# Sparse attention heads: factors moved to the end of their own step, the even head's transposes and their copies moved forward

**Profiler page.** One profiled execution on the slowest core, in us unless ns is written; L12 is line 12 of the kernel. 1 busy time (PEld: TensorE's weight loads), 2 busy tenths in 40 slices (PEclk: granted clock), 3 DMA queues, 4 the chain that ended last, 5 costly groups with the idle time before them and its releaser, 6 DMA issues.

```text
span 2692.2 us, 32057 instructions
## 1 busy us (share of the span) xinstructions
PE 2627.0 (98%) x13106; PEld 2142.9 (80%) x13106; DVE 1403.9 (52%) x2074; ACT 1009.4 (37%) x1561; POOL 184.9 (7%) x167
## 2 busy tenths in 40 slices
PE   7999999999999999999999999989999999999998
PEld 5888788888786667888888888878878888888887
DVE  6688577774435645555444544244424455544432
ACT  3677422222346754222323232232224553322221
POOL 0000100000104531000110000000000000000000
PEclk8999999999999999999999999999999999999999
DMA  7433245565211002333332233322222222233331
GB/s 286 147 126 111 76 167 183 175 207 155 95 65 34 25 16 79 95 103 98 100 98 86 94 94 102 94 79 96 100 84 97 79 71 94 86 95 103 96 95 58
DMA packets 78754, 278.86 MB, mean 104 GB/s; under 512 B 8704, under 2 KB 11008, under 8 KB 78224
## 3 DMA queue, kind: packets, MB, share of 16 engines
q1 hardware_dynamic: 78608, 276.82, 31.7%
HBM read 274.69 MB, written 2.10 MB: 103 GB/s over the span
## 4 chain that ended last, share of the span: by engine, by line
PE 93%; DVE 4%; ACT 2%; issue 1%; DMA 0%; SPq 0%; DVEq 0%; ACTq 0%
PE bank L543 27%; PE bank L545 27%; PE bank L544 27%; PE bank L611 1%; PE bank L612 1%; PE bank L613 1%; PE bank L859 1%; PE bank L886 1%; DVE w_lo L1639 1%; PE bank L486 1%; ACT w_hi L1091 1%; PE bank L904 1%; DVE h_lo_f L1731 1%; DVE nsa_probs L2048 0%; DVE nsa_probs L2026 0%
## 5 line engine op out<-in xcount | busy, mean ns | idle before, releaser
L543 PE MATMUL bank<-h_hi,w_hi 128*128 128x512 f32 (+1 forms) x2288 | 882.3, 386 | 22.0 <-ACT nsa_probs_t L1397 7.6
L545 PE MATMUL bank<-h_hi,w_lo 128*128 128x512 f32 (+1 forms) x2288 | 871.4, 381 | 0.0
L544 PE MATMUL bank<-h_lo,w_hi 128*128 128x512 f32 (+1 forms) x2288 | 871.3, 381 | 0.0
L1639 DVE TENSOR_TENSOR w_lo<-raw,w_hi 128x1024 fp32r<-128x1024 f32 (+2 forms) x430 | 521.3, 1226 | 476.2 <-ACT w_hi L1091 476.0
L1091 ACT ACTIVATE w_hi<-raw 128x1024 fp32r<-128x1024 f32 (+2 forms) x430 | 435.1, 1032 | 389.3 <-PE bank L545 334.3
L543 PEld LDWEIGHTS bank<-h_hi,w_hi 128*128 128x128 f32 x2288 | 433.0, 189 | 111.3 <-ACT nsa_probs_t L1397 10.9
L545 PEld LDWEIGHTS bank<-h_hi,w_lo 128*128 128x128 f32 x2288 | 432.8, 189 | 82.4
L544 PEld LDWEIGHTS bank<-h_lo,w_hi 128*128 128x128 f32 x2288 | 433.2, 189 | 80.8 <-issue 0.7
L543 PE MATMUL bank<-mid_hi,w_hi 128*128 128x512 f32 (+1 forms) x770 | 290.3, 377 | 0.0
L544 PE MATMUL bank<-mid_lo,w_hi 128*128 128x512 f32 (+1 forms) x770 | 289.4, 376 | 0.0
L545 PE MATMUL bank<-mid_hi,w_lo 128*128 128x512 f32 (+1 forms) x770 | 289.4, 376 | 0.0
(11 more groups left out here) (334 smaller groups left out, 2697.1 us busy)
## 6 DMA issues: line engine op xcount, KB each, us to landing
raw<-in_up SPq DMA_DIRECT2D x88, 512.0 KB, 3.5
raw<-in_bup SPq DMA_DIRECT2D x88, 512.0 KB, 3.4
raw<-in_ada SPq DMA_DIRECT2D x80, 512.0 KB, 4.5
raw<-in_down SPq DMA_DIRECT2D x32, 512.0 KB, 3.6
raw<-in_bdown SPq DMA_DIRECT2D x32, 512.0 KB, 3.5
raw<-in_b_conv SPq DMA_DIRECT2D x24, 512.0 KB, 3.3
staged<-in_ada SPq DMA_DIRECT2D x16, 512.0 KB, 14.6
raw<-in_down SPq DMA_DIRECT2D x16, 384.0 KB, 3.1
```

The source lines that it names most:

```text
L543: e.matmul(out[:, tokens], hi[:, ws], x_hi, start=first and i == 0, stop=False)
L544: e.matmul(out[:, tokens], hi[:, ws], x_lo, start=False, stop=False)
L545: m = e.matmul(out[:, tokens], lo[:, ws], x_hi, start=False, stop=last and i == nk - 1)
L1639: e.tensor_tensor(w_lo[q % SPLIT_SLOTS][:, 0:n], source[:, 0:n], hi.bitcast(F32), ALU.subtract).then_inc(weights_lo.up(q), 1)
```

**Starting point.**

- median of 3 runs: 2692.08 us (2692.05 to 2692.38)
- the profiled execution's own time: 2693.97 us
- span of the profile: 2692.2 us, granted clock 0.99
- TensorE matmul busy: 2627.0 us (98%)
- TensorE weight loads busy: 2142.9 us (80%)
- VectorE busy: 1403.9 us (52%)
- ScalarE busy: 1009.4 us (37%)
- GpSimd busy: 184.9 us (7%)

**Reference program.**

```python
def nsa_mixer(h, w_in, w_out, cmp_pe, cmp_w1, cmp_w2):
    ...
        p_c = jax.nn.softmax(jnp.where(valid_c, s_c, NEG_INF), axis=-1)
        ...
        o_c = jnp.einsum('bghqn,bngd->bqghd', p_c, vc)
        ...
        s_s = jnp.where(mask_s, s_s, NEG_INF).reshape(B, G, HPG, Q_BLOCK, k_sel_n * SEL_LEN)
        o_s = jnp.einsum('bghqm,bgqmd->bqghd', jax.nn.softmax(s_s, axis=-1), v_sel)
        ...
        o_w = jnp.einsum('bghqs,bsgd->bqghd', jax.nn.softmax(jnp.where(mask_w, s_w, NEG_INF), axis=-1), vw)
        return gb[..., 0, None] * o_c + gb[..., 1, None] * o_s + gb[..., 2, None] * o_w
```

**Change tried.**

`factors(t)` moves on VectorE from behind the first maxima of step `t + 1` to the end of step `t`. TensorE's transposes of the even head move from behind the third score group to behind the second one, ahead of the later keys or the values. ScalarE's copies of them move from behind the second exponentials to ahead of them.

```diff
@@ tensor_program
                 scores(t, 0)
                 scores(t, 1)
+                if t >= 1:
+                    transposes(t - 1, 0)
                 if t < 2:
                     later_keys(5 + 2 * t)
                 else:
...
                 scores(t, 2)
-                if t >= 1:
-                    transposes(t - 1, 0)
                 if pair < 7:
                     query_half(pair + 1, br)
@@ scalar_program
                     exponentials_of(t, 0)
+                if 1 <= t < 17:
+                    transposed_copy(t - 1, 0)
+                if t < 16:
                     exponentials_of(t, 1)
...
                 if t < 2:
                     keys_copy(5 + 2 * t)
-                if 1 <= t < 17:
-                    transposed_copy(t - 1, 0)
                 if t < 16:
                     exponentials_of(t, 2)
@@ vector_program
                 if t < 16:
                     maxima(t, 0)
-                if 1 <= t < 17:
-                    factors(t - 1)
-                if t < 16:
                     maxima(t, 1)
                     if br == 0:
                         compressed_max(pair)
                 if t < 16:
                     maxima(t, 2)
+                    factors(t)
```

**Forecast.** TensorE's instruction queue was taken as the limit in the sparse-head steps. Winning 8.5 us of idle plus 2 to 3 us by estimate, less perhaps 1 us in the second step, left about 10.5 us: 2681.5 us, range 2677 to 2686.5.

**Outcome.** The edit hardly moved the run time (-0.19%).

The changed kernel takes 2687.82 us (median of 20 runs, 2686.32 to 2689.38) against 2692.40 us for the kernel before (20 runs, 2690.49 to 2697.43). The ratio is 0.9981, 95% interval 0.9974 to 0.9987: a gain of about 4.6 us, less than half of the 10.5 us forecast, and above the forecast range, which ended at 2686.5. Spans of the two profiles: 2692.2 and 2684.8 us.

What follows compares the result with a forecast made beforehand.

Steps and rivals of the forecast that it cites:

- What bounds the steady steps: Sparse-head steps: TensorE's instruction queue is the limit, busy 23.75 of 25 us; only about 1.25 us idle per pair can be won.
- The gross gain: Sparse-head steps: 8.5 us from full pairs plus 2 to 3 us by estimate, about 10.5 us left after the second step.
- 8.5 us for seven pairs: TensorE around the even head's transposes: 1.22 us of idle won in each of seven full pairs of steps.
- modelled ends and even steps: TensorE: idle beyond the listed 0.26 us after the last score group, and some tenths in even steps; 2 to 3 us added.
- The slack for the factors: Scaling on VectorE could end near 893.6, the transposes' new place is at 896.25; some 2.6 us are left.
- the strongest way to the other side: Factors slip past the transposes' new place; TensorE waits 1.5 us in each of 15 steps, 2705 us; slower by over 0.2%: 0.04.
- the second step gives perhaps 1 us back: Second step: the key product stands right behind the transposes and waits for their copies, losing perhaps 1 us.
- 0.96 us wait: Query product waits 0.96 us for a PSUM bank: copies follow second exponentials, whose maxima queued behind the factors.

**Why the prediction was half right: the waits went, one new one was mis-sized.**

**What caused the measured outcome.** From the first scores of the sparse heads to the first output product that waits for its weights, the stretch measured here, the change won 5.3 us net: 11.1 us outside of the second step (t = 1), less 5.85 us lost in it, as it went from 14.18 to 20.03 us. In that step a key product stands right behind the transposes and needs the PSUM bank that ScalarE's copy of them frees. The copies stood behind exponentials that were themselves late, so TensorE idled for 4.17 us and then ran for about 3.7 us at a granted clock of 0.50, the lower of its two levels. With only the order of that step put back, it took 14.19 us, and the whole stretch 214.6 us instead of 220.5 (before: 225.8). With only ScalarE's copies moved ahead of the exponentials in that step, it took 14.32 us and the stretch 214.8.

**What bounds the steady steps: right.** The prediction said that TensorE's queue sets the time and only its idle, about 1.25 us per pair of steps, can be won. TensorE's idle in the steady steps went from 1.25 us of 25 to none (875 to 900 us of both traces), and odd steps from 12.08 to 10.73 us. Outside of the steady steps it did not hold: in the third step the change won 3.4 us and in the second it lost 5.85.

**The gross gain: near in size, in part by luck.** Its terms, 8.5 us for seven pairs plus 2 to 3 us by estimate for modelled ends and even steps, less 1 us, give 9.5 to 10.5 us; it took the upper end. Measured: six odd steps, not seven, of 1.35 us (8.1 us), five even ones of 0.08 us (0.4), and 3.4 us in the third step (15.49 to 12.09 us), less 0.8 us lost in the fifteenth and sixteenth. So the modelled ends and even steps were worth 1.2 us (six times 0.13, and 0.4), not 2 to 3. The third step held a wait of 1.83 us for the copies and a stretch at half clock behind it, which the prediction did not look at; that its estimate covered this gain is luck. Before the change, TensorE's query product in that step (start, duration, wait) was:

```profile
827.67 0.55 PE L543 MATMUL bank<-h_hi,w_hi 128*128 128x256 f32 x1 [1.83 <-ACT nsa_probs_t L1397]
```

**The slack for the factors: right for the step that was read.** Forecast 2.6 us between the end of the scaling and the transposes' new place in an even step; measured 2.5 us. In odd steps, which were not looked at, it is 1.1 us (855.84 to 856.90), still enough: the strongest way to the other side that was named, a wait for the factors in each step and 2705 us, did not come.

**The failed step: "the second step gives perhaps 1 us back".** It gave back 5.85 us. The wait was named and its size was guessed, not followed. With 5.85 in place of 1, the 11.1 us won elsewhere leave 5.3; with 1 us, they would have left 10.1, near the forecast 10.5. The chain is in the trace of the changed kernel: the transposes end at about 803.4 us; VectorE has the factors of the step before (to 802.3) and two weight splits (2.35 us) ahead of the first maxima, which start at 804.52, 4.1 us into the step (2.7 before, behind the same splits); ScalarE's exponentials start at 804.84 and take 2.07 us; the copies start at 806.91 and the key product at 807.54. That is 4.17 us of wait. Another 1.7 us went to the clock: nine matmuls took 3.75 us instead of about 2.1. The prediction had no term for the clock. How much of the 4.17 us each cause is worth was not run apart: by estimate from the start of the maxima, the factors' new place is 1.4 us of it, and the copies' place behind the exponentials the rest.

**Which part of the change earned the gain.** For the 0.96 us wait the prediction named both the copies' old place and the factors in front of the maxima, and moved both. With the factors moved alone, and the transposes and copies where they were, the stretch took 215.5 us: 10.4 us less than before and 5.1 less than with the whole change, and the kernel took 2682.99 us against 2693.09 before on the same chip (ratio 0.9961, 0.9946 to 0.9976). The factors had held both the transposes and, through the second maxima and exponentials, the copies. The two order changes alone made the kernel 2% slower (2748.59 us), as the transposes then waited for the factors in each step, 2.4 or 3.7 us from the fourth step on and 5.1 and 4.2 us in the second and third. Added to the moved factors they win 0.1 us a step from t = 2 to 13 and cost 5.84 us in the second.

**A small one at the end.** In the sixteenth step the factors now stand ahead of the result's low half on VectorE, and the value products wait 1.21 us for it (TensorE, changed kernel). From that step's first scores to the first waiting output product the time grew from 38.84 to 39.41 us. With the factors moved alone this wait is there too (1.24 us), and with only the orders changed the trace lists none.

```profile
982.15 2.37 PE L904 MATMUL bank<-nsa_probs_t,nsa_v 128*64 128x512 f32 x16 [1.21 <-DVE nsa_o_lo L2075]
```

What stays open is small: by whole times the two kernels with the second step mended are 3 us faster than the changed kernel, and by the stretch 5.7 and 5.9 us. Whole times are too coarse to tell these apart: ahead of and behind the stretch, where nothing was changed, the six traces differ by up to 3.7 us (2464.3 to 2468.0 us), and the intervals of the ratios are wide (0.9957 to 0.9982 against 0.9974 to 0.9987).

The Trainium skill, "Perfetto Trace Analysis", section "Optimization Strategy", says to take the gaps on the limiting engine, find what each waits for, and make those dependencies start sooner. Here this has to be done for the first steps too: the steady ones gained, and the loss lay in a step with another order of work.

**What to carry to other kernels.**

Follow a reordering through the irregular steps at the start and the end of a loop, where other work stands behind the moved instructions, and follow it through each engine's queue. When one stage holds back two others, move that stage first and measure it alone: here it won 10.4 us, and the two moves that came with it cost half of that. Price a wait of several microseconds on TensorE with the slower matmuls behind it.

**What the runs showed of the hardware that was not expected.**

**The clock falls after some idle stretches, and not by their length alone.** After 4.17 us of idle in the changed kernel and after 3.71 us in the kernel with only the orders changed, the matmuls ran slow. So they did after the listed 1.83 us in the kernel before:

```profile
828.00:831.00 3.00, 3.00 (x15) 3.00 (x15) 0.18 (x1) 2.72 (x7) 2.24 (x2) 0.50 0.00 0
```

After 2.38 us of idle in the kernel with only the orders changed they did not: the transposes at 862.04 and the value products behind them took 1.28 and 2.37 us, the value products as long as in the changed kernel's steady steps.

```profile
862.00:866.00 4.00, 3.96 (x28) 2.26 (x30) 2.23 (x8) 2.63 (x8) 4.00 (x4) 1.00 0.02 4
```

The Trainium skill, "TensorE: Matmul & The Clock Gate", section "What's actually happening", says that the throttled state is the default and that activity releases it; the traces agree with the second half, as the slow matmuls from 807.54 to 811.29 us of the changed kernel gave way to fast ones while the work went on; no run here shows which state is the default.

**GpSimd's scaling became slower though nothing in it changed.** Its 64 instructions in the sparse heads, before and then after (line view of GpSimd: busy, mean ns, idle before):

```profile
L2362 POOL TENSOR_SCALAR nsa_probs<-nsa_probs,nsa_sums 128x128 f32<-128x128 f32 (+1 forms) x64 | 73.2, 1157 | 189.7 <-DVE nsa_sums L2044 189.7
```

```profile
L2361 POOL TENSOR_SCALAR nsa_probs<-nsa_probs,nsa_sums 128x128 f32<-128x128 f32 (+1 forms) x64 | 82.4, 1302 | 172.2 <-DVE nsa_sums L2045 172.2
```

With the factors moved alone they are busy for 82.3 us too, and with only the orders changed for 73.2, so the factors' move brings it. Three groups of four in the changed kernel:

```profile
800.43 6.73 POOL L2361 TENSOR_SCALAR nsa_probs<-nsa_probs,nsa_sums 128x128 f32<-128x128 f32 x4 [89.40 <-DVE nsa_sums L2045]
...
854.27 5.68 POOL L2361 TENSOR_SCALAR nsa_probs<-nsa_probs,nsa_sums 128x128 f32<-128x128 f32 x4 [5.00 <-DVE nsa_sums L2045]
...
864.40 4.59 POOL L2361 TENSOR_SCALAR nsa_probs<-nsa_probs,nsa_sums 128x128 f32<-128x128 f32 x4 [4.45 <-DVE nsa_sums L2045]
```

With no weight split on VectorE inside, four take 4.59 us; with one (856.08, 1.21 us) 1.1 us more; with two (802.25, 2.35 us) 2.1 us more. There the surplus is nearly the time of the splits, but in the group from 955.68 a split of 1.36 us cost only 0.3 us. Before, with no split inside, four took 4.57 or 4.58 us each time. The Trainium skill, "GPSIMD Engine Reference", section "1. Specifications", says that GpSimd shares its SBUF interfaces with VectorE and contends with instructions of two SBUF inputs, and the split is one; the traces fit, as the same four instructions were slower only where a split ran. It cost nothing here: neither trace lists an engine that waited for GpSimd.
